# Moving convolutions, gate projections and a layer norm to earlier head pairs of a decoder block, with more weight buffers

**Trace summary.** One profiled execution on the slowest core, in us unless ns is written; L12 is line 12 of the kernel. 1 busy time (PEld: TensorE's weight loads), 2 busy tenths in 40 slices (PEclk: granted clock), 3 DMA queues, 4 the chain that ended last, 5 costly groups with the idle time before them and its releaser, 6 DMA issues.

```text
span 631.8 us, 8761 instructions; the slowest of 8 cores (623.4 to 631.8 us)
## 1 busy us (share of the span) xinstructions
PE 596.9 (94%) x3378; PEld 510.9 (81%) x3378; DVE 503.2 (80%) x793; ACT 344.5 (55%) x433; POOL 33.8 (5%) x61
## 2 busy tenths in 40 slices
PE   4899999999999999999999999799678999999996
PEld 2798988889989889889898887687567977888884
DVE  2662996985995986949949989779779777999995
ACT  5654752524443425325434257658486766877784
POOL 2320110100000100100001000000000000000000
PEclk9999999999999999999999999899779998999999
DMA  8903541612722603315116058799999988999950
GB/s 254 288 2 100 152 161 43 204 56 80 254 69 65 203 34 105 130 33 185 55 65 201 34 148 270 265 284 334 325 331 299 333 274 267 323 338 323 314 200 33
DMA packets 33420, 117.42 MB, mean 186 GB/s; under 512 B 4625, under 2 KB 4785, under 8 KB 33362
## 3 DMA queue, kind: packets, MB, share of 16 engines
q1 hardware_dynamic: 31104, 112.74, 54.8%
q0 software_dynamic: 2128, 3.96, 2.3%
q10 hardware_dynamic: 146, 0.16, 0.2%
HBM read 116.16 MB, written 0.66 MB: 185 GB/s over the span
## 4 chain that ended last, share of the span: by engine, by line
PE 72%; DVE 13%; DMA 9%; ACT 3%; issue 2%; SPq 0%; DVEq 0%; ACTq 0%
PE ps L344 28%; PE ps L377 17%; PE ps L361 10%; DMA w_raw<-wt 9%; PE ps L358 6%; PE ps L436 5%; DVE w_lo L322 5%; PE ps L653 3%; PE ps L638 2%; DVE u_acc L1230 1%; DVE u_odd L1230 1%; ACT w_hi L317 1%; DVE nmax L1319 1%; PE ps L560 1%; PE ps L826 1%
## 5 line engine op out<-in xcount | busy, mean ns | idle before, releaser
L344 PE MATMUL ps<-h_t,w_hi 128*128 128x512 f32 (+1 forms) x608 | 178.5, 379 | 2.4 <-DVE h_t L446 2.4
L322 DVE TENSOR_TENSOR w_lo<-w_raw,w_hi 128x1024 fp32r<-128x1024 f32 x135 | 162.4, 1218 | 18.4 <-ACT w_hi L317 17.9
L317 ACT ACTIVATE w_hi<-w_raw 128x1024 fp32r<-128x1024 f32 x138 | 143.8, 1055 | 54.8 <-DMA w_raw<-wt 28.8
L344 PEld LDWEIGHTS ps<-h_t,w_hi 128*128 128x128 f32 x608 | 111.4, 194 | 23.5 <-DVE h_t L446 2.8
L344 PE MATMUL ps<-h_t,w_lo 128*128 128x512 f32 (+1 forms) x304 | 114.3, 376 | 0.0
L361 PE MATMUL ps<-h_t,w_hi 128*128 128x256 f32 (+2 forms) x384 | 91.7, 317 | 0.0
L344 PEld LDWEIGHTS ps<-h_t,w_lo 128*128 128x128 f32 x304 | 58.7, 193 | 11.0
L358 PE MATMUL ps<-h_t,w_lo 128*128 128x128 f32 (+2 forms) x384 | 65.1, 251 | 0.0
L358 PEld LDWEIGHTS ps<-h_t,w_lo 128*128 128x128 f32 x384 | 60.9, 188 | 0.0
L361 PEld LDWEIGHTS ps<-h_t,w_hi 128*128 128x128 f32 x384 | 58.8, 192 | 0.0
L377 PE MATMUL ps<-w_hi,n_t 128*128 128x512 f32 x176 | 57.7, 399 | 0.0
(11 more groups left out here) (219 smaller groups left out, 986.3 us busy)
## 6 DMA issues: line engine op xcount, KB each, us to landing
w_raw<-wt SPq DMA_DIRECT2D x138, 512.0 KB, 5.4
raw_more<-wt SPq DMA_DIRECT2D x32, 512.0 KB, 11.5
gate<-wt SPq DMA_DIRECT2D x10, 512.0 KB, 11.1
xin<-x SPq DMA_DIRECT2D x8, 512.0 KB, 12.1
raw_k<-wt SPq DMA_DIRECT2D x7, 512.0 KB, 8.4
raw_m<-wt SPq DMA_DIRECT2D x6, 512.0 KB, 10.1
row<-rows POOLq DMA_DIRECT2D x5, 512.0 KB, 8.4
merged<-wt SPq DMA_DIRECT2D x5, 512.0 KB, 12.2
```

The costliest lines, as they stand in the source:

```text
L317: act.activation(weights(n)[HI], raw(n), ACT.Copy).then_inc(w_hi_done, 1)
L322: eng.tensor_tensor(lo, raw(n), hi.bitcast(F32), ALU.subtract).then_inc(w_lo_p if by_pool(n) else w_lo_v, 1)
L344: last = pe.matmul(o, w[a][:, kd * P:(kd + 1) * P], moving(i, kd, b), start=(kd == 0 and a == b), stop=(kd == KD - 1 and a == LO))
```

**Old kernel.**

- time, median of 3 runs: 633.21 us (631.96 to 634.29)
- profiled execution, its own time: 633.61 us
- span of the profiled core (slowest of 8, 623.4 to 631.8 us): 631.8 us
- TensorE (PE) busy: 596.9 us, 94%
- VectorE (DVE) busy: 503.2 us, 80%
- ScalarE (ACT) busy: 344.5 us, 55%
- DMA: 117.42 MB, mean 186 GB/s

**Reference program.**

```python
y_a = a_b * causal_depthwise_conv(a_c * a_u, conv_a)          # 3 taps
y_a = y_a @ w_out_a
o = forgetting_attention(q, k, v, log_f)                      # 16 heads, causal, with decay
y_b = o @ w_out_b
u = c_val * sigmoid(c_gate)
u = causal_depthwise_conv(u, conv_c) + conv_c_bias            # 31 taps
u = silu(layer_norm(u, ln_c_gain, ln_c_bias))
y_c = u @ w_out_c
ga, gb, gc = split(sigmoid(concat([g_a, g_b, g_c]) + b_gate), 3)
merged = ga * y_a + gb * y_b + gc * y_c
x = x + merged @ w_o
x = x + memory_cross_attention(rms_norm(x), mem_n, ...)
x = x + swiglu_ffn(rms_norm(x), ...)
```

**Change tried.** The branches of the eight blocks are spread over the first five iterations and their convolutions over the first six, one of them in two parts with 26 taps ahead of the rest, twice over. Gate c is computed at the end of the sixth iteration, written to DRAM and read back later; gate b at the end of the seventh; gate a in the eighth, behind the last scores. The sums of the layer norm go into the gates c and b, its scaling into the seventh iteration. The window is kept as two tensors (`h_a`, `h_b`), and raw slots are opened and closed in named rooms: seven open at `N_MID` behind the values of the last pair, one more later.

```diff
-BRANCHES = [[1], [2, 3]] + [[e + 2] for e in range(2, PAIRS - 2)] + [[]]
+BRANCHES = [[1], [2, 3], [4], [5, 6], [7], [], []]
+CONV_FIRST, CONV_LATE, LATE_TAPS = {0: 0, 1: 1, 2: 2, 3: 4, 4: 5, 5: 7}, {2: 3, 4: 6}, 26
+E_GC, E_GB = 5, 6
...
-RAW_STAGES = ((0, RAW), (T_OB + 9, 4), (T_O + 16, 4), (T_XV + 22, 4))
+N_MID, N_OWN, N_MORE, N_MEM_T, N_LATE = T_GB + 10, T_OB + 17, T_OB + 18, T_O + 4, T_FF + 14
+RAW_ROOMS = ((R_ALWAYS, 0, RAW, 0, T_END), (R_EARLY, RAW, 4, N_MID, N_MEM_T), (R_MID, RAW + 4, 3, N_MID, T_END),
+             (R_OWN, RAW + 7, 1, N_OWN, N_MEM_T),
+             (R_MORE, RAW + 8, 4, N_MORE, T_END), (R_LATE, RAW, 2, N_LATE, T_END), (R_LAST, RAW + 2, 2, N_LATE, T_END))
...
-            if n == RAW_STAGES[1][0]:
+            if n == N_MID:
+                sp.wait_ge(gemm_done, T_V[PAIRS - 1] + 1)
+            if n == N_OWN:
+                sp.wait_ge(gemm_done, T_GA + KD)
+            if n == N_MORE:
                 sp.wait_ge(pv_done, PAIRS)
...
@@ TensorE, the iterations @@
-                if e + 2 == PAIRS:
-                    pe.wait_ge(k_lo, PAIRS)
-                    own_gemm(pe, T_GB, KD, psum[0], own)
+                if e == E_GC:
+                    pe.wait_ge(k_lo, e + 2)
+                    own_gemm(pe, T_GC, KD, psum[0], own, ready_gc)
+                if e == E_GB:
+                    pe.wait_ge(k_lo, e + 2)
+                    own_gemm(pe, T_GB, KD, psum[0], own, ready_gb)
+            scores(PAIRS - 1)
+            pe.wait_ge(v_lo, PAIRS)
+            own_gemm(pe, T_GA, KD, psum[1], own, ready_ga)
+            outputs(PAIRS - 1)
...
@@ VectorE, in each iteration @@
-                    convolution(e)
-                    if e + 2 < PAIRS:
+                    if e - 1 in CONV_LATE:
+                        conv_taps(CONV_LATE[e - 1], range(LATE_TAPS, KC))
+                        conv_sum(CONV_LATE[e - 1])
+                    if e in CONV_FIRST:
+                        convolution(CONV_FIRST[e])
                         conv_a(BRANCHES[e - 1][-1] if e else 0)
...
-                if e + 2 == PAIRS:
-                    conv_a(e + 1)
-                    convolution(e + 1)
+                if e in CONV_LATE:
+                    v.wait_ge(u_ready, CONV_LATE[e] + 1)
+                    conv_taps(CONV_LATE[e], range(LATE_TAPS))
...
+                if e == E_GC:
+                    splits.before(T_GC + 5)
+                    v.wait_ge(mean_done, 1)
+                    v.tensor_tensor(u_acc[:, :, :], u_acc[:, :, :], all_tiles(mean_sb), ALU.subtract).then_inc(xc_ready, 1)
+                    splits.before(T_GC + KD)
+                    gate_add(prob[:, 1, :], psum[0], 1, T_GC + KD)
...
+                if e == E_GB:
+                    splits.before(T_GB + 5)
+                    v.wait_ge(root_done, 1)
+                    v.reciprocal(rstd[:, :], rstd[:, :]).then_inc(rstd_done, 1)
```

More of the change, by code:

```diff
@@ L95 @@
 use(len(TILE_AT), T_END - len(TILE_AT))
-NEXT = T_Q[1:] + [T_GC]
+NEXT = T_Q[1:] + [T_GA]
 C_CONVC = 0
@@ L111 @@
 AHEAD = SPLIT - 1
-RAW_STAGES = ((0, RAW), (T_OB + 9, 4), (T_O + 16, 4), (T_XV + 22, 4))
+R_ALWAYS, R_EARLY, R_MID, R_MORE, R_LATE, R_LAST, R_OWN = range(7)
+N_MID, N_OWN, N_MORE, N_MEM_T, N_LATE = T_GB + 10, T_OB + 17, T_OB + 18, T_O + 4, T_FF + 14
+RAW_ROOMS = ((R_ALWAYS, 0, RAW, 0, T_END), (R_EARLY, RAW, 4, N_MID, N_MEM_T), (R_MID, RAW + 4, 3, N_MID, T_END),
+             (R_OWN, RAW + 7, 1, N_OWN, N_MEM_T),
+             (R_MORE, RAW + 8, 4, N_MORE, T_END), (R_LATE, RAW, 2, N_LATE, T_END), (R_LAST, RAW + 2, 2, N_LATE, T_END))
+RAW_SLOTS = RAW + 12
 B_MEM = TB
@@ L130, in raw_ring @@
 def raw_ring():
-    slots, before, last = [], [], {}
+    slots, places, before, last = [], [], [], {}
     for n in range(T_END):
-        count = sum(c for start, c in RAW_STAGES if n >= start)
-        i = min(range(count), key=lambda s: (last.get(s, -1), s))
+        open_now = {s0 + i: (room, i) for room, s0, count, start, end in RAW_ROOMS if start <= n < end
+                    for i in range(count)}
+        i = min(open_now, key=lambda s: (last.get(s, -1), s))
         slots.append(i)
+        places.append(open_now[i])
         before.append(last.get(i))
         last[i] = n
-    return slots, before
-RAW_SLOT, RAW_BEFORE = raw_ring()
-RAW_SLOTS = sum(c for _, c in RAW_STAGES)
+    return slots, places, before
+RAW_SLOT, RAW_PLACE, RAW_BEFORE = raw_ring()
 RAW_USES = [RAW_SLOT[:n + 1].count(RAW_SLOT[n]) for n in range(T_END)]
+LAST_EARLY = max(n for n in range(T_END) if RAW_PLACE[n][0] == R_EARLY)
 def raw_slot(n):
@@ L193, in build @@
             with ExitStack() as s8:
[L194 to L199, removed]
+                raw_early = sb("raw_early", [P, 4, T], scope=s8)
+            with ExitStack() as s7:
+                raw_late = sb("raw_late", [P, 2, T], scope=s7)
+                ff_t = sb("ff_t", [P, 2, 4, 2, P], R32, scope=s7)
+            mem_t = sb("mem_t", [P, KD, 2, N_MEM], R32, scope=s1)
+            raw_mid = sb("raw_mid", [P, 3, T], scope=s1)
+            u_sq = sb("u_sq", [P, KD, P], scope=s1)
+        h_a = sb("h_a", [P, KD, 2, HALF], R32)
+        with ExitStack() as s5:
             with ExitStack() as s9:
                 gate_a = sb("gate_a", [P, D], scope=s9)
[L202 to L214, removed]
+                raw_own = sb("raw_own", [P, 1, T], scope=s9)
+                z_t = sb("z_t", [P, KD, 2, P], R32, scope=s9)
+                mem_in = sb("mem_in", [P, MB, D], scope=s9)
+            prob_x = sb("prob_x", [P, XH, N_MEM], scope=s5)
+            q_x = sb("q_x", [P, 2, XH, P], R32, scope=s5)
+            xn2 = sb("xn2", [P, D], scope=s5)
+            o_x = sb("o_x", [P, 2, XH, P], R32, scope=s5)
+            v_x = sb("v_x", [P, MB, 2, XW], R32, scope=s5)
+            n_t = sb("n_t", [P, KD, 2, P], R32, scope=s5)
+        h_b = sb("h_b", [P, KD, 2, HALF], R32)
         with ExitStack() as s3:
@@ L223, in build @@
         row = sb("row", [P, D])
+        with ExitStack() as s6:
+            k_x = sb("k_x", [P, XH, 2, N_MEM], R32, scope=s6)
+            pt_x = sb("pt_x", [P, 2, XH * MB, P], R32, scope=s6)
+        with ExitStack() as s11:
+            raw_last = sb("raw_last", [P, 2, T], scope=s11)
         gate = [sb(f"gate{g}", [P, D]) for g in range(2)]
@@ L241, in build @@
         c_st = pt[0:NH, 0, :, :].rearrange("p j t -> p (j t)").rearrange("p (s t) -> p s t", s=2)
+        gate_c_rows = nc.dram_tensor("gate_c_rows", (P, D), F32, kind="Internal").ap()
         c_rows = nc.dram_tensor("c_rows", (NH, 2, T), F32, kind="Internal").ap()
-        raw_slots = [w_raw[:, i, :] for i in range(RAW)] + [raw_more[:, i, :] for i in range(4)]
-        raw_slots += [gate[0][:, :], gate[1][:, :], merged[:, :], part[:, :]]
-        raw_slots += [t[:, i, :] for t in (raw_k, raw_m) for i in range(2)]
+        rooms = {R_ALWAYS: w_raw, R_EARLY: raw_early, R_MID: raw_mid, R_MORE: raw_more,
+                 R_LATE: raw_late, R_LAST: raw_last, R_OWN: raw_own}
         u_flat = u_acc[:, :, :].rearrange("p k t -> p (k t)")
@@ L295, in raw @@
         def raw(n):
-            return raw_slots[raw_slot(n)]
+            room, i = RAW_PLACE[n]
+            return rooms[room][:, i, :]
         def load_tile(sp, n):
@@ L472, in _ @@
                 load_tile(sp, n)
-                if n == T_OC + 4:
+                if n == T_OA + 3:
+                    sp.wait_ge(s_ready, 2 * PAIRS)
+                    sp.wait_ge(gate_c_moved, 16)
+                    sp.dma_start(gate[1][:, :], gate_c_rows).then_inc(gate_c_moved, 16)
+                if n == T_O:
                     sp.wait_ge(gemm_done, T_GA + KD)
@@ L536, in _ @@
                     pool.dma_start(c_rows, c_st.bitcast(F32)).then_inc(c_saved, 16)
+                if e == E_GC + 1:
+                    pool.wait_ge(v_trans, E_GC + 2)
+                    load_row(R_GATE_C)
             pool.wait_ge(v_trans, PAIRS)
             load_row(R_GATE_B)
-            pool.wait_ge(g_added, 1)
-            load_row(R_GATE_C)
             pool.wait_ge(g_added, 2)
@@ L560, in _ @@
                 last = pe.matmul(o, ones[0:1, :], u_flat[0:1, i * HALF:(i + 1) * HALF], start=True, stop=True)
-            last.then_inc(gain_ps, 1)
+            last.then_inc(gain_spread, 1)
             pe.wait_ge(const_done, 6)
@@ L576, in first_products @@
                 pe.wait_ge(n_lo, 2 * i + 2)
-                return column_products(pe, n, [ps[:, cols]], lambda _, kd, s: h_t[:, kd, s, cols])
+                part_of = (h_a, h_b)[i // 2]
+                there = slice(i % 2 * 2 * P, (i % 2 + 1) * 2 * P)
+                return column_products(pe, n, [ps[:, cols]], lambda _, kd, s: part_of[:, kd, s, there])
             def first_keys(i):
@@ L592, in keys @@
             def keys(e):
+                if e == E_GC + 2:
+                    pe.wait_ge(g_added, 1)
                 column_products(pe, T_K[e], halves(psum[0]), window_half).then_inc(gemm_done, 1)
@@ L633, in scores @@
                 pe.wait_ge(ab_ready, branches)
```

(133 more changed lines are left out.)

41 lines of the change are left out of this document (13 added, 28 removed).

**Effect.** Change in run time: -0.9%.

The kernel after takes 628.18 us (median of 4 runs, 626.56 to 629.36) against 633.15 us before (4 runs, 631.96 to 634.29): a ratio of 0.991, 95% interval 0.9885 to 0.9935. It is faster by 5.0 us, or 0.8%, where 16 us were forecast. The profiled execution took 629.36 us; its slowest core has a span of 627.6 us, and the medians of the two groups of four cores fell from 628.0 and 627.4 us to 622.0 and 620.6 us.

What follows compares the result with a forecast made beforehand. The weight-tile stream was taken to bound the kernel where the change acts; of 13.3 us TensorE idle time and 8.6 us of clock, about 16 us would return: 633.2 - 16 gives 617 us, range 605 to 631 us.

Steps and rivals of the forecast that it cites:

- late stretch: From 372 to 492 us, said to be bound by weight-tile loading; about 16 us were expected back there.
- that part of the forecast: Layer norm, the gate's addition and eight splits of 1.22 us were to leave the crowded 372 to 492 us.
- 23.1 us of ScalarE's idle time: Between 372 and 492 us ScalarE idled this long ahead of splits for unlanded tiles; the change was to cover most.
- 11 us of running ahead from seven more slots: Seven more slots opening at the start of the last gate's stream were to be worth 11 us of running ahead.
- 13 us of transfer that leave the crowded stretch: One gate's eight tiles, 1.6 us each at 325 GB/s, were to move to an earlier, slack stretch.
- VectorE as the next limit: After the gain, VectorE's 1.22 us per tile against TensorE's faster row tiles was to become the next limit.
- The strongest way to the other side: Two iterations holding two convolutions, 10.7 us more each on VectorE, might stall TensorE: about 640 us; slower had chance 0.10.
- The clock: In three late 20 us stretches TensorE's granted clock fell to 0.91, 0.83 and 0.83, costing 8.6 us of full-speed time.

**Why the prediction was too large.**

**The outcome.** The forecast was that eight tiles of one gate, moved to an earlier stretch with slack, and seven more slots for tiles would take 16 us off a late stretch bound by the stream of weight tiles. The change brought 5.0 us, because that stretch stayed bound by the stream. With half of the bytes loaded from the gates to w_o the kernel after drops by 11.1 us, to 617.1 us; the kernel before drops by 9.3 us with the same edit, to 622.9 us. With a noise of a few us on each drop, no fall in what the stream costs can be seen. The measured gain is of another kind: without the stream's cost the two kernels still stand 5.8 us apart. The 5.2 us that TensorE waited for the layer norm's result in the kernel before stayed at 4.8 us with half of the bytes and are gone after the change, so that part of the forecast held; how the 5.8 us divide among the moved pieces no run separates. The gain of 0.8% lies within 2% of the kernel before, what the forecast calls the same, to which it gave a chance of 0.09. That 628 us lies within its range of 605 to 631 us is owed to its width.

**What bounds the kernel: right.** The prediction said that the stream binds the late stretch. Halving the bytes in the kernel before showed it. But the size was off from the start: that took 9.3 us away, while the forecast counted on covering most of 23.1 us of ScalarE's idle time and on 16 us in all. ScalarE's idle time ahead of a split is not TensorE's: between 340 and 500 us TensorE waited 16.3 us in all, 1.9 us of them directly for a split tile and 5.2 us for the layer norm.

**The step that failed: 11 us of running ahead from seven more slots, with 13 us of transfer that leave the crowded stretch beside them.** The running ahead was taken from the number of slots, and when they would be filled was not asked. In the trace of the kernel after the loads nearly stood still from 361 to 385 us (the DMA engines were busy for 0.07 of the time), and the seven slots were first filled at 386.25 us, 5.6 us after the last pair's values were done, because the queue of loads, which works in order, stood at a tile whose slot is freed by a split (VectorE taking a tile's remainder) that VectorE's list has behind the outputs. The kernel before has a lull at the same place (0.11 from 355 to 369 us). From there on the slots closed the gaps of the stream (a DMA share of 0.94 before, 1.00 after), but they did not start it sooner. With that one split put ahead of the outputs the kernel took 620.5 us (mean of two), 7.7 us less than the kernel after; with the split there and the loads held to their old start it took 625.7 us. So 4 to 5 us hang on the start of the loads alone. With this one line the change would have come to 11.8 us below the kernel before that ran beside it.

The 13 us of transfer did leave, but the eight tiles took their TensorE work with them: eight such tiles ran from 368.07 to 379.44 us in the trace of the kernel before, 11.4 us. So the stretch lost 13 us of transfer and 11.4 us of work behind which transfers are hidden; net, 1.6 us. This is an estimate from the trace: no run moved the gate alone.

**VectorE as the next limit: in part right, but not reached.** The prediction named VectorE's 1.22 us per tile as what binds next. Halving VectorE's remainders, some 25 us of work, brought 2 to 3 us in the kernel after. Only with the split moved ahead or with half of the bytes is VectorE nearly always busy (58.2 and 59.1 us of 60).

**The strongest way to the other side: rightly held to be unlikely.** The danger was that convolutions crowded into two iterations would stall TensorE there. They fill VectorE to 48.8 and 48.4 us in 50, and TensorE stays busy for 50.00 of 50 us in both. They added 7.2 and 8.7 us and not the 10.7 us assumed, as only 26 of the second convolution's 31 taps are in the same iteration (26 at 0.344 us are 8.9 us).

**The clock.** Of the late stretch's 20 us slices three had 0.91, 0.83 and 0.83 before; between 400 and 500 us the lowest after is 0.91. A fraction means a part of the stretch at 1.2 GHz and the rest at 2.4. In the kernel after the slower products stand behind waits of TensorE: from 420.7 us it had no work for 1.9 us, then products at about half speed until 426 us; from 458.6 us no work for 2.0 us, then the same until 464 us. Between 400 and 500 us the loss of full-speed time, added up over the slices, fell from 8.6 to 3.6 us, and TensorE's idle time from 15.6 to 11.3 us. Part of that was given back: the mean clock fell from 0.96 to 0.91 between 500 and 540 us, and a new wait of 2.1 us for gate c's sum ends at 356.4 us.

The Trainium skill, Perfetto Trace Analysis, section Optimization Strategy, says that where the most-contended engine changes over a kernel, interleaving its regimes may improve the time. The change does that, and the runs here show little of it: gate c's tiles are computed from 336.8 us on, the DMA share from 300 to 350 us rose from 0.32 to 0.47, and yet the stream's cost did not visibly fall (9.3 us before, 11.1 us after, by halving the bytes).

**What to carry to other kernels.**

Moving a whole product out of a stretch bound by transfers should gain its transfer time minus the compute time that hid other transfers, by the estimate here 13 minus 11.4 us; more buffers start the stream no sooner than the queue reaches them (386.25 us here). So look up when the load queue really starts again, and which instruction in which engine's list frees the slot it stands at: where an engine idles ahead of such a release, moving that release is a cheap repair, here one line for about 7 us. When work is moved out of an engine's list, look again at what stays behind it: here the convolution went and the split stayed. Loading half of each tile in both kernels, with all other work kept, separates a gain on the stream from any other.

**What the runs showed of the hardware.**

Tiles issued in a burst land late, the first one too. The first of the seven tiles issued between 386.25 and 391.7 us landed 9.3 us later, at 395.57 us, although 512 KB at the stretch's 317 GB/s are 1.65 us. The median from issue to landing between 330 and 500 us was 13.9 us for `raw_mid`, 15.2 us for `raw_early` and 15.3 us for `w_raw`, against 5.5 us for `w_raw` over the whole kernel: it is the stretch, not the slot.

A bias row of 512 KB, issued by GpSimd at 412.14 us into this stream, took 9.1 us and held gate a's sum until 421.2 us; the row issued at 337.3 us, ahead of the crowded stretch, took 6.4 us. The Trainium skill, DMA: Bandwidth & Descriptors, section Issuing engines are not separate DMA queues, says that transfers run on the same 16 DMA engines and interleave, whichever engine started them. By that page a queue of its own is no way past the tiles, and the 9.1 us against 6.4 agree.

The saturated stream ran at 317 GB/s from 386 to 500 us. The Trainium skill, HBM Reference, section Specifications (TRN2), gives about 358 GB/s for a core; the measured rate is 11% below it, and between 386 and 500 us single stretches of 20 us reached 330.
